# Constants made inside the first projection's block, with large loads issued ahead of small ones

### What is the reference?

```python
def rms_norm(x, w):
    xf = x.astype(jnp.float32)
    y = xf * lax.rsqrt(jnp.mean(xf * xf, axis=-1, keepdims=True) + EPS)
    return (y * w.astype(jnp.float32)).astype(x.dtype)
...
h = rms_norm(x, norm_w)
proj = h @ w_in
(qkv_a, z_a, a_in, b_in, q_b, k_b, v_b, z_b, gate_a, gate_b) = jnp.split(proj, IN_SPLIT_IDX, axis=-1)
...
q_b = rms_norm(q_b.reshape(B, T, DA_HEADS, 2, DA_QK_DIM), q_norm_w)
k_b = rms_norm(k_b.reshape(B, T, DA_HEADS, 2, DA_QK_DIM), k_norm_w)
```

### What does the change do?

`phase_constants` and its block are gone. A class `Constants` holds the same work as four functions that the attention projection calls from its own block. SyncE issues x tile 0, then `norm_w`, then x tile 1, the weights of the first category, x tiles 2 and 3, and only then the four column loads. ScalarE waits for `norm_w` ahead of its first use and for the scaled query column ahead of tile 16; TensorE waits for the three GpSimd constants ahead of its first transpose; VectorE scales the query column in the turn of tile 8. The range of semaphores that a later stage clears starts at the new class's first one.

```diff
-def phase_constants(nc, k, ins):
-    with ExitStack() as ctx:
...
-        block = ctx.enter_context(nc.Block())
-        @block.sync
-        def _(sp):
-            with nc.allow_non_contiguous_dma(reason="small per-channel weights, once"):
-                sp.dma_start(k.norm_w[:, :], ins["norm_w"].rearrange("(a p) -> p a", p=P)).then_inc(s_load, 16)
-                for tile, name in ((k.qw_col, "q_norm_w"), (k.kw_col, "k_norm_w")):
-                    for half in range(2):
-                        sp.dma_start(tile[half * QK:(half + 1) * QK, :], ins[name].rearrange("(d o) -> d o", o=1)).then_inc(s_load, 16)
-            sp.wait_ge(s_load, 16 * 5)
...
-            dve.wait_ge(s_load, 16 * 5)
-            nc.vector.tensor_scalar(k.qw_col[:, :], k.qw_col[:, :], float(QK) ** -0.5, None, ALU.mult)
+class Constants:
+    MADE = ("ident", "tri_incl", "ident_b")
...
+    def load_norm(self, sp):
+        with self.nc.allow_non_contiguous_dma(reason="small per-channel weights, once"):
+            sp.dma_start(self.k.norm_w[:, :], self.ins["norm_w"].rearrange("(a p) -> p a", p=P)).then_inc(self.s_norm, 16)
+    def load_columns(self, sp):
+        with self.nc.allow_non_contiguous_dma(reason="small per-channel weights, once"):
+            for tile, name in ((self.k.qw_col, "q_norm_w"), (self.k.kw_col, "k_norm_w")):
+                for half in range(2):
+                    sp.dma_start(tile[half * QK:(half + 1) * QK, :], self.ins[name].rearrange("(d o) -> d o", o=1)).then_inc(self.s_cols, 16)
...
+    def vector(self, dve):
+        dve.wait_ge(self.s_cols, 16 * 4)
+        self.nc.vector.tensor_scalar(self.k.qw_col[:, :], self.k.qw_col[:, :], float(QK) ** -0.5, None, ALU.mult).then_inc(self.s_query, 1)
...
             load_x(0)
+            const.load_norm(sp)
             load_x(1)
             load_w(V_)
             load_x(2)
             load_x(3)
+            const.load_columns(sp)
             decay.sync(sp)
...
         def _(pool):
+            const.pool(pool)
             decay.pool_masks(pool)
...
             x_square(1)
+            act.wait_ge(const.s_norm, 16)
             x_hi(0)
...
+                if n == TT:
+                    act.wait_ge(const.s_query, 1)
...
+                if n == TT // 2:
+                    const.vector(dve)
...
+            pe.wait_ge(const.s_made, len(const.MADE))
             x_transpose(0)
...
-            phase_constants(nc, k, ins)
```

More of the change, by code:

```diff
@@ new lines, with __init__, pool @@
+class Constants:
+    MADE = ("ident", "tri_incl", "ident_b")
+    def __init__(self, nc, k, ins, ctx):
+        self.nc, self.k, self.ins = nc, k, ins
+        sem = lambda n: ctx.enter_context(nc.semaphore("const_" + n))
+        self.s_norm, self.s_cols, self.s_query = sem("norm_loaded"), sem("columns_loaded"), sem("query_column_scaled")
+        self.s_fill, self.s_made = sem("filled"), sem("made")
+    def load_norm(self, sp):
[6 more added lines that the diff above has]
+                    sp.dma_start(tile[half * QK:(half + 1) * QK, :], self.ins[name].rearrange("(d o) -> d o", o=1)).then_inc(self.s_cols, 16)
+    def pool(self, pool):
+        nc, k, s_fill, s_made = self.nc, self.k, self.s_fill, self.s_made
+        nc.gpsimd.memset(k.ident[:, :], 0.0).then_inc(s_fill, 1)
+        nc.gpsimd.memset(k.tri_incl[:, :], 1.0).then_inc(s_fill, 1)
+        nc.gpsimd.memset(k.minus_half[:, :], -0.5).then_inc(s_fill, 1)
+        pool.wait_ge(s_fill, 3)
+        nc.gpsimd.affine_select(out=k.ident[:, :], in_=k.ident[:, :], compare_op=ALU.not_equal, fill=1.0,
+                                base=0, pattern=[[-1, P]], channel_multiplier=1).then_inc(s_made, 1)
+        nc.gpsimd.affine_select(out=k.tri_incl[:, :], in_=k.tri_incl[:, :], compare_op=ALU.is_ge, fill=0.0,
+                                base=0, pattern=[[1, P]], channel_multiplier=-1).then_inc(s_made, 1)
+        pool.wait_ge(s_made, 2)
+        nc.gpsimd.tensor_copy(k.ident_b[:, :], k.ident[:, :]).then_inc(s_made, 1)
+        pool.wait_ge(s_made, 3)
+    def vector(self, dve):
+        dve.wait_ge(self.s_cols, 16 * 4)
+        self.nc.vector.tensor_scalar(self.k.qw_col[:, :], self.k.qw_col[:, :], float(QK) ** -0.5, None, ALU.mult).then_inc(self.s_query, 1)
@@ L233, in phase_attn_proj @@
     with ExitStack() as ctx:
+        const = Constants(nc, k, ins, ctx)
         sem = lambda n: ctx.enter_context(nc.semaphore("ap_" + n))
@@ L261, in phase_attn_proj @@
         decay = Decay(nc, k, ins, ctx, ps_decay)
-        k.spent = range(k.first_spent, decay.s_m.num + 1)
+        k.spent = range(const.s_norm.num, decay.s_m.num + 1)
         block = ctx.enter_context(nc.Block())
```

### What did one profiled run look like?

How to read it: one execution, slowest core, us unless ns; L and a number is a source line. 1 busy time by engine, 2 the same in 40 slices (tenths; PEclk the granted TensorE clock), 3 DMA queues, 4 the chain that set the end, 5 groups by cost and what they waited for, 6 DMA issues and landing times. The chain is left out here.

```text
span 897.8 us, 14215 instructions; the slowest of 8 cores (889.1 to 897.8 us)
## 1 busy us (share of the span) xinstructions
PE 786.6 (88%) x5546; PEld 697.4 (78%) x5546; DVE 517.7 (58%) x1067; ACT 354.1 (39%) x773; POOL 163.0 (18%) x163
## 2 busy tenths in 40 slices
PE   2899999999869999999999988929779868986597
PEld 1799998888748887888888888829779736766596
DVE  2554543433425777655454553896954659996681
ACT  3655541311323434333333334623233457663440
POOL 1000002632200111110000007400000115434320
PEclk9999999999979999999999999955967979999699
DMA  5643424332261344445355249101116959530341
GB/s 139 217 128 111 113 38 130 94 86 78 82 154 26 81 112 118 107 122 147 86 144 146 78 130 245 37 2 49 48 49 131 231 114 275 114 101 7 116 165 48
DMA packets 132707, 98.64 MB, mean 110 GB/s; under 512 B 14240, under 2 KB 120736, under 8 KB 132512
## 3 DMA queue, kind: packets, MB, share of 16 engines
q1 hardware_dynamic: 132640, 97.74, 41.1%
HBM read 70.98 MB, written 26.74 MB: 109 GB/s over the span
## 5 line engine op out<-in xcount | busy, mean ns | idle before, releaser
L58 PE MATMUL ap_ps<-ap_w_hi,h_hi 128*128 128x260 f32 (+1 forms) x400 | 133.9, 335 | 5.8 <-DVE ap_w_lo L416 4.3
L60 PE MATMUL ap_ps<-ap_w_hi,h_lo 128*128 128x260 f32 (+1 forms) x400 | 131.0, 328 | 0.0
L59 PE MATMUL ap_ps<-ap_w_lo,h_hi 128*128 128x260 f32 (+1 forms) x400 | 130.5, 326 | 0.0
L752 DVE SCALAR_TENSOR_TENSOR cp_acc<-cp_ps,taps,cp_acc 128x512 f32<-128x512 f32 (+2 forms) x96 | 72.0, 750 | 72.1 <-ACT cp_acc L688 69.9
L58 PE MATMUL cp_ps<-h_hi,cp_kv_hi 128*128 128x512 f32 x256 | 102.1, 399 | 5.3 <-DVE cp_kv_lo L741 5.3
L59 PE MATMUL cp_ps<-h_lo,cp_kv_hi 128*128 128x512 f32 x256 | 100.9, 394 | 0.0
L60 PE MATMUL cp_ps<-h_hi,cp_kv_lo 128*128 128x512 f32 x256 | 100.9, 394 | 0.0
L58 PEld LDWEIGHTS ap_ps<-ap_w_hi,h_hi 128*128 128x128 f32 x400 | 76.9, 192 | 12.7 <-DVE ap_w_lo L416 5.0
L60 PEld LDWEIGHTS ap_ps<-ap_w_hi,h_lo 128*128 128x128 f32 x400 | 76.8, 192 | 6.4
L59 PEld LDWEIGHTS ap_ps<-ap_w_lo,h_hi 128*128 128x128 f32 x400 | 76.9, 192 | 5.9
L58 PE MATMUL cp_ps_own<-h_hi,cp_own_hi 128*128 128x256 f32 (+1 forms) x224 | 65.5, 292 | 3.4 <-DVE cp_own_lo L741 3.4
(11 more groups left out here) (263 smaller groups left out, 1791.4 us busy)
## 6 DMA issues: line engine op xcount, KB each, us to landing
w_stage<-in_w_in SPq DMA_DIRECT2D x48, 512.0 KB, 5.6
ap_x_ring<-in_x SPq DMA_DIRECT2D x16, 512.0 KB, 5.1
k_s<-ap_x_ring SPq DMA_DIRECT2D x32, 256.0 KB, 2.8
a_s<-cp_out_t SPq DMA_DIRECT2D x32, 256.0 KB, 3.6
early_keys<-k_s SPq DMA_DIRECT2D x12, 512.0 KB, 20.2
v_s<-ap_v_out SPq DMA_DIRECT2D x16, 256.0 KB, 2.8
dl_K<-a_s SPq DMA_DIRECT2D x16, 256.0 KB, 5.9
dl_V<-a_s SPq DMA_DIRECT2D x16, 256.0 KB, 4.6
```

What stands on the lines that cost most here:

```text
L58: nc.tensor.matmul(out, w_hi, x_hi, start=first, stop=False)
L59: nc.tensor.matmul(out, w_hi, x_lo, start=False, stop=False)
L60: return nc.tensor.matmul(out, w_lo, x_hi, start=False, stop=last)
L752: nc.vector.scalar_tensor_tensor(part, bank(turn, back, start), taps[:, tap_tile(turn), TAPS - 1 - back:TAPS - back], part, ALU.mult, ALU. ...
```

### What were the times without the change?

| what | value |
|---|---|
| time, median of 3 (lowest to highest) | 898.65 us (896.8 to 900.25) |
| the profiled execution: time | 899.48 us |
| its span on the slowest core (all cores) | 897.8 us (889.1 to 897.8) |
| TensorE busy, share of the span | 786.6 us, 88% |
| VectorE, ScalarE, GpSimd busy | 517.7, 354.1, 163.0 us |
| mean granted TensorE clock, by core | 0.927 to 0.935 |
| DMA | 98.64 MB, mean 110 GB/s |

### What did the forecast say?

The prediction took the start to be bound by a wait, then by transfers to about 35 us. 7.72 us of earlier start less 0.45 us of issue gave about 7.3 us: 898.65 - 7.3 = 891.4 us, range 887.5 to 895.5 us.

### What happened to the run time?

Faster: a run takes 0.54% less time than it did.

| | kernel before | changed kernel |
|---|---|---|
| time, median (lowest to highest), 7 runs each | 898.64 us (896.36 to 921.65) | 893.85 us (891.22 to 894.5) |
| ratio of the times, 95% interval | | 0.9946 [0.9931, 0.9961] |
| again, in a later series of runs | 895.08 us | 890.56 us, 0.9951 [0.9934, 0.9968] |
| profiled execution: time, span of the slowest core | 899.48, 897.8 us | 894.09, 892.3 us |
| mean granted TensorE clock, by core | 0.927 to 0.935 | 0.924 to 0.940 |

Single runs that are some 3 to 7% longer than the rest, as the one of 921.65 us, are disturbed ones, and no ratio or mean of spans here includes them. The kernel is 4.8 us faster; by the interval, 3.5 to 6.2 us.

What follows compares the result with a forecast made beforehand.

Steps and rivals of the forecast that it cites:

- x starts 7.72 us earlier: Start of the kernel: x tile 0 can be issued where `norm_w` was, at 0.81 us instead of 8.53 us.
- `norm_w` costs what stands behind it its 0.45 us of issue: SyncE's queue at the start: one issue ahead of x tile 1 and the weights, charged 0.45 us against the gain.
- The weights and x set the pace up to 35 us, and the shift of their landings is the shift of the end: From 15.97 to about 35 us: transfers set the pace, so a shift of about 7.3 us reaches the end.
- The columns ahead of x tile 4 cost nothing: Four column loads ahead of x tile 4: about 2 x 1.20 us of issue into a full queue, charged nothing.
- The earlier start may move a clock dip into the kernel: Granted clock: one more slice at half costs about 11 us, ending near 902.5 us; slower by over 0.5%: chance 0.03.

### Why the forecast had the right direction, and where its size was off

The forecast was 891.4 us, 7.3 us faster; the kernel took 893.85 us against 898.64 us, 4.8 us faster, or 3.5 to 6.2 us by the interval. The cause is the one that was forecast: the first loads of x and of the weights no longer stand behind the issue and the landing of five small loads. In the mean of the eight cores x is issued at 0.80 us instead of 7.28 us, the last weight piece of the first category lands 4.3 us earlier (20.6 against 24.9 us), and the cores end 5.2 us earlier. In a second execution of both kernels the piece came 3.6 us earlier, and over the timed runs beside it the cores ended 4.1 us earlier.

Of the forecast 7.3 us, 3.0 us are missing at the landing of that piece. The start that was gained is 6.5 us in the mean of the cores and not 7.7 us, which is 1.2 us of it; the other 1.8 us went because x tile 1 and the weights lost 2.2 us behind the earlier start, where 0.45 us had been charged. In the second execution these two parts are 2.6 and 1.1 us.

Over five kernels that move the start, the mean of the cores' spans follows the landing of the last weight piece to within 0.8 us. Each landing here is against 23.4 us in the second execution of the kernel before, each span against the kernel before on the same chip (the first, second and fourth kernel ran on another chip than that execution):

| kernel | last weight piece, us earlier | mean span over the timed runs, us less |
|---|---|---|
| `norm_w` waited for in its own block, columns late | 1.8 | 2.6 |
| all five small loads first, no block | 1.5 | 1.8 |
| the change | 3.6 | 4.1 |
| the change without the load of `norm_w` (filled with ones) | 3.7 | 4.1 |
| the change with `norm_w` loaded four times | -0.4 | -0.3 |

Point by point:

- *x starts 7.72 us earlier.* This is the step that was mis-sized. It was taken from the slowest core of one execution, which waited 4.3 us for the last small load. In that execution the cores waited either about 1.7 or about 4.3 us, and x was issued at 7.28 us in the mean; in a second execution of the kernel before every core waited about 1.6 to 2.1 us and issued x at 5.95 us. The start gained is 5.15 to 6.5 us in the mean of the cores. Of 5.15 us, about 2.95 are the issue of the five small loads, 1.7 the wait for their landing, and the rest the passage from one block to the next.
- *`norm_w` costs what stands behind it its 0.45 us of issue.* Also too small, as far as x tile 1 goes. It landed 3.1 to 3.7 us after tile 0, in the kernel before 1.6 to 1.8 us, and 2.2 us when `norm_w` was filled with ones instead of loaded. With the load issued four times it was 7.1 us: (7.1 - 2.2) / 4 = 1.2 us a load, for 4 KB, beside 1.6 to 1.8 us for 512 KB of x. While the pieces of the four loads went through, the DMA engines moved 1 to 6 GB/s. Part of the cost is the issue itself, which grows when such loads follow each other: three more of them held SyncE for 4.11 us, where the first took 0.42 us. With one load x tile 1 was issued only 0.47 us later (1.72 against 1.25 us) and landed 0.9 to 1.4 us later than with none. The Trainium skill, page "DMA: Bandwidth & Descriptors", section "Rules for kernel authors", says that a non-contiguous last dimension lowers to one descriptor per element. The trace agrees: on the slowest core of each run the first 24 us have 1,788 packets under 512 B without the load of `norm_w` and 2,863 with it, 1,075 more for 1,024 elements (the windows are cut at 24 us).
- *The weights and x set the pace up to 35 us, and the shift of their landings is the shift of the end.* Right. In the mean of the cores the lead is 4.3 us at the landing of the last weight piece, 5.2 us at the last store of the first category and 5.2 us at the end. The 0.9 us that are gained on the way go with the granted clock: before, all eight cores had a stretch at half clock in the first 40 us, in the changed kernel four, and the cores without one were about 1.7 us shorter from that landing to the last store of the first category. In the second execution, with five such cores before and six after, 0.5 us went the other way.
- *The columns ahead of x tile 4 cost nothing.* Right as far as the time shows, though the four took more than the 2.4 us of issue that the forecast named: behind the weight loads the two `kw_col` issues alone held SyncE for 4.41 us on the slowest core. Tile 4 landed at 27.0 us in the mean of the cores, still 3.4 us earlier than before, and the last store of the first category came 5.2 us earlier.
- *The earlier start may move a clock dip into the kernel.* It did not: the mean granted clock of the cores was 0.924 to 0.940, before 0.927 to 0.935, and no slice that stood at 9 before has gone to half. In the first 40 us there were fewer stretches at half clock in one execution (four cores for eight) and one more in the other (six for five).

The other explanation of the smaller gain, that eight cores loading at once slow each other, was tested and fell: with `norm_w` waited for in its own block, all cores issued x within 0.3 us of each other and the last weight piece came 17.7 us after it, as in the kernel before (17.4 and 17.6 us).

Open is the rest of what the transfers give back. Even with `norm_w` filled with ones the last weight piece came 18.9 us after the first issue, 1.2 to 1.4 us more than with a start at 3.95 us (`norm_w` in its own block) or at 5.95 us (the kernel before). And that kernel's last piece, at 19.7 us, is hardly earlier than that of the changed kernel in its second execution (19.8 us), while it was 0.9 us earlier than in the first (20.6 us); the mean span fell by 4.1 us with that load and without it. That one load's cost reaches x tile 1 is shown. How much of it reaches the end is not: only the slope over four loads is known, (23.8 - 19.7) / 4 = 1.0 us each at the last weight piece.

### What carries over to other kernels?

Before a wait at the start of a kernel is taken as the gain of removing it, read it on every core: the page follows the slowest core, and its wait of 4.3 us was 1.7 us on half of the others. Count a load of single elements ahead of large ones at the time for which it occupies the queue, here 1.0 to 1.2 us for 4 KB by the kernel with four of them, and not at the 0.42 us that one issue takes. Follow the landing of the last piece that the first matmuls need; what it moves by arrived at the end here, within about a microsecond.

### What did the runs show of the hardware that was not expected?

- The last of the same four 64-element loads of the columns landed at 5.4 to 5.8 us on twelve and at 8.1 to 8.2 us on four of sixteen cores seen in two executions of one kernel, although the loads were issued at the same times to within 0.05 us. What makes the slow group was not tried.
- A load of 4 KB in 4-byte pieces kept the DMA engines partly busy at 1 to 6 GB/s, and four of them held x tile 1 back by about 1.2 us each. Three more such loads than in the changed kernel cost 6.1 us of its time, 4.4 us in the mean of the cores' spans.
- A DMA issue is not of fixed length for SyncE: the two `kw_col` issues took 1.20 us behind three other small loads and 4.41 us behind the weights, and three `norm_w` issues in a row 4.11 us, where the one ahead of them took 0.42 us.
- On the twelve cores with a stretch of 3.4 us or more at half clock (1.2 of 2.4 GHz) in the first 40 us, the rest of the first category took 107.9 to 108.6 us, on the four without one 106.3 to 106.8 us, in the first profiles of both kernels.
